# RMS norms split between ScalarE's squares and VectorE's scaling, and head norms by logarithm and exponential, in a two-block transformer kernel

**Trace summary.** How to read it: one execution, slowest core, us unless ns; L and a number is a source line. 1 busy time by engine, 2 the same in 40 slices (tenths; PEclk the granted TensorE clock), 3 DMA queues, 4 the chain that set the end, 5 groups by cost and what they waited for, 6 DMA issues and landing times.

```text
span 3425.9 us, 38030 instructions
## 1 busy us (share of the span) xinstructions
PE 2766.0 (81%) x13522; PEld 1759.9 (51%) x13522; DVE 2400.7 (70%) x4388; ACT 1207.0 (35%) x2904; POOL 974.8 (28%) x809
## 2 busy tenths in 40 slices
PE   6997799676877775777996878766697789989898
PEld 5876468332532221234674645222242556969696
DVE  4566968878789884758687657888746764556554
ACT  3112432223334442434224133333334354543263
POOL 0003324334444453444341044554335000000000
PEclk8998999887989998888997989888898899999999
DMA  8977989899999999999997699999999663555454
GB/s 301 353 293 273 374 350 412 336 369 405 423 421 422 418 412 410 391 417 401 394 368 293 246 398 396 427 427 419 404 413 403 261 225 136 205 197 196 160 197 147
DMA packets 278320, 1155.90 MB, mean 337 GB/s; under 512 B 20127, under 2 KB 21344, under 8 KB 179392
## 3 DMA queue, kind: packets, MB, share of 16 engines
q0 software_dynamic: 113344, 813.02, 57.7%
q1 hardware_dynamic: 163064, 334.76, 26.5%
q10 hardware_dynamic: 1736, 5.90, 0.4%
HBM read 1149.48 MB, written 4.13 MB: 337 GB/s over the span
## 4 chain that ended last, share of the span: by engine, by line
PE 43%; DMA 27%; DVE 16%; issue 8%; ACT 4%; POOL 2%; SPq 0%; DVEq 0%; POOLq 0%; ACTq 0%
DMA arena<-in_peer_uv,arena 19%; PE ps L1482 8%; PE ps L1044 5%; PE ps L1046 5%; PE ps L1045 5%; PE ps L1399 4%; DVE arena L3040 3%; DMA ring<-in_w_in 2%; DVE arena L3053 2%; PE ps L1446 2%; PE ps L1502 2%; PE ps L1248 1%; PE ps L1556 1%; PE ps L1148 1%; PE ps L1311 1%
## 5 line engine op out<-in xcount | busy, mean ns | idle before, releaser
L1482 PE MATMUL ps<-arena 128*128 128x512 f32 x1996 | 1077.4, 682 | 399.8 <-ACT arena L2121 382.7
L3364 POOL DMA_INDIRECT arena<-in_peer_uv,arena x732 | 905.9, 1238 | 1263.0 <-PE ps L1482 795.5
L1482 PEld LDWEIGHTS ps<-arena 128*128 128x128 f32 x1996 | 403.0, 213 | 1003.3 <-ACT arena L2121 618.1
L3040 DVE CUSTOM_DVE_ANT_0 arena<-arena,hA 128x1024 f32<-128x1024 f32 x476 | 573.4, 1224 | 228.2 <-DMA arena<-in_peer_uv,arena 222.5
L2116 ACT ACTIVATE arena<-arena 128x1 f32<-128x1 f32 x768 | 155.4, 202 | 1353.1 <-DVE arena L3040 1351.6
L3040 DVE CUSTOM_DVE_ANT_0 arena<-arena,hB 128x1024 f32<-128x1024 f32 x256 | 310.0, 1225 | 154.3 <-DMA arena<-in_peer_uv,arena 150.4
L2507 DVE TENSOR_TENSOR w_lo<-ring,w_hi 128x1024 fp32r<-128x1024 f32 x220 | 264.9, 1223 | 146.0 <-ACT w_hi L1888 139.9
L3053 DVE SCALAR_TENSOR_TENSOR arena<-arena 128x1024 f32<-128x1024 f32 x227 | 290.8, 1281 | 32.1 <-ACT arena L2118 29.3
L1888 ACT ACTIVATE w_hi<-ring 128x1024 fp32r<-128x1024 f32 x220 | 230.5, 1058 | 205.1 <-DMA ring<-in_w_mlp_out 87.4
L1044 PE MATMUL ps<-hT_hi,w_hi 128*128 128x256 f32 x992 | 286.1, 288 | 15.1 <-DVE hT_lo L2515 14.8
L1046 PE MATMUL ps<-hT_hi,w_lo 128*128 128x256 f32 x992 | 283.1, 285 | 0.0
(11 more groups left out here) (362 smaller groups left out, 3430.8 us busy)
## 6 DMA issues: line engine op xcount, KB each, us to landing
arena<-in_w_mod SPq DMA_DIRECT2D x52, 1024.0 KB, 9.5
ring<-in_w_in SPq DMA_DIRECT2D x16, 2048.0 KB, 26.4
ring<-in_w_mlp_in SPq DMA_DIRECT2D x64, 512.0 KB, 5.4
ring<-in_w_mlp_out SPq DMA_DIRECT2D x64, 512.0 KB, 5.9
ring<-in_peer_wq SPq DMA_DIRECT2D x12, 2048.0 KB, 27.5
ring<-in_w_in SPq DMA_DIRECT2D x44, 512.0 KB, 7.5
hA<-in_w_mod SPq DMA_DIRECT2D x13, 1024.0 KB, 10.8
ring<-in_attn_w_qkv SPq DMA_DIRECT2D x24, 512.0 KB, 6.0
```

What stands on the lines that cost most here:

```text
L1482: mm = pe.matmul(ps[:, 6 + c, :], place(j)[:, 0:P], place(j)[:, D + c * CW:D + (c + 1) * CW], start=start, stop=stop)
L3040: dve.tensor_tensor_reduce(row, row, peer_buf[p][:, t, :], 1.0, 0.0, ALU.mult, ALU.add, dots[:, column(j):column(j) + 1]).then_inc(dot_don ...
L3364: pool.indirect_dma_start(place(j), None, A["peer_uv"], at).then_inc(uv_full[slot_of[j]], 16)
```

**Starting point.**

- median of 3 runs: 3426.05 us (3424.2 to 3429.56)
- the profiled execution's own time: 3427.72 us
- its span in the profile: 3425.9 us
- busy TensorE / VectorE / ScalarE / GpSimd: 2766.0 (81%) / 2400.7 (70%) / 1207.0 (35%) / 974.8 (28%) us
- chain that ended last, by engine: PE 43%, DMA 27%, DVE 16%, issue 8%, ACT 4%, POOL 2%

**Task.**

```python
def rms_norm(x, g):
    xf = x.astype(jnp.float32)
    y = xf * lax.rsqrt(jnp.mean(xf * xf, axis=-1, keepdims=True) + EPS)
    return (y * g.astype(jnp.float32)).astype(x.dtype)

def modulate(h, shift, scale):
    return h * (1 + scale) + shift

def peer_ffn(h, wq, subkeys, u, v):      # 16384 experts, 8 heads x 16 chosen for each token
...
    def block(args):
        hk, ek, gk = args
        act = jax.nn.gelu(jnp.einsum('ted,td->te', u[ek], hk), approximate=False)
        return jnp.einsum('te,ted->td', gk * act, v[ek])
...
def second_block(...):
...
        h_lat = h_lat + mod_l[2] * rms_norm_2(y_l, norm_mix_post[i])
        v_l = modulate_2(rms_norm_2(h_lat, norm_mlp_pre[i]), mod_l[3], mod_l[4])
        h_lat = h_lat + mod_l[5] * rms_norm_2(squared_relu_mlp(v_l, w_mlp_in[i], w_mlp_out[i]), norm_mlp_post[i])
```

**Patch.** Row norms: ScalarE squares and sums the rows and takes the root, while VectorE multiplies the rows with the scale; the reciprocal root and the shift follow in one instruction. Head norms: ScalarE computes exp(-0.5 ln(mean square + eps)) instead of a root, VectorE multiplies the head outputs with G before it arrives, and VectorE's reciprocal over the whole tile is gone. The post norm of the stage with an output bias (`out_stage(2)`) is arranged in the same way. A dummy activation ahead of the head norms now calls the logarithm instead of the root. A new semaphore `tile_ready` orders the squares after the rows they read.

```diff
             def norm_pieces(name, slot, turn=None):
                 yield slot
-                root(0)
+                if name == "n_x0":
+                    act.wait_ge(x_in, 16)
+                elif name == "p_x0":
+                    act.wait_ge(resid, resid_no["r_x0"] + 1)
+                elif name == "n_x1":
+                    act.wait_ge(peer_out, 4)
+                else:
+                    act.wait_ge(ctx2_in, 16)
+                root_tiles(cs if name == "n_kv" else xs)
                 yield from turn_pieces(name, hT, turn or slot + 3)
...
             def root_out(n, bank):
                 act.wait_ge(o_ms, n + 1)
-                act.activation(ORS.rearrange("p h t -> p (h t)"), ps[:, bank:bank + 2, :].rearrange("p a b -> p (a b)"),
-                               ACT.Sqrt, bias=eps[:, 0:1]).then_inc(o_root, 1)
+                ors = ORS.rearrange("p h t -> p (h t)")
+                st.do(act.activation(ors, ps[:, bank:bank + 2, :].rearrange("p a b -> p (a b)"), ACT.Ln, bias=eps[:, 0:1]))
+                st.settle()
+                act.activation(ors, ors, ACT.Exp, scale=-0.5).then_inc(o_root, 1)
 
             def square_tile(n, t, bank):
                 act.wait_ge(o_done, n + 1)
@@ -1990,16 +2002,29 @@
 
             def root_tile_out(n, t, bank):
                 act.wait_ge(o_ms, n + 1)
-                act.activation(ORS[:, :, t * P:(t + 1) * P], ps[:, bank, :].rearrange("p (h t) -> p h t", h=HEADS),
-                               ACT.Sqrt, bias=eps[:, 0:1]).then_inc(o_root, 1)
-
-            def root_tile(t):
-                roots[0] += 1
-                act.wait_ge(ms_ready, roots[0])
-                act.activation(stat[:, t:t + 1], stat[:, t:t + 1], ACT.Sqrt, bias=eps[:, 0:1]).then_inc(root_ready, 1)
-
-            def turn_tile(name, t):
-                root_tile(t)
+                ors = ORS[:, :, t * P:(t + 1) * P]
+                st.do(act.activation(ors, ps[:, bank, :].rearrange("p (h t) -> p h t", h=HEADS), ACT.Ln, bias=eps[:, 0:1]))
+                st.settle()
+                act.activation(ors, ors, ACT.Exp, scale=-0.5).then_inc(o_root, 1)
+
+            def root_tile(src, t, junk):
+                st.do(act.activation(junk, src[:, t, :], ACT.Square, accum_out=stat[:, t:t + 1]))
+                st.settle()
+                act.activation(stat[:, t:t + 1], stat[:, t:t + 1], ACT.Sqrt, scale=1.0 / D,
+                               bias=eps[:, 0:1]).then_inc(root_ready, 1)
+
+            def root_tiles(src):
+                for t in range(NT):
+                    st.do(act.activation(junk_rows[t], src[:, t, :], ACT.Square, accum_out=stat[:, t:t + 1]))
+                st.settle()
+                act.activation(stat[:, 0:NT], stat[:, 0:NT], ACT.Sqrt, scale=1.0 / D, bias=eps[:, 0:1]).then_inc(root_ready, 1)
+
+            def turn_tile(name, gate, src, t):
+                if t == 0:
+                    act.wait_ge(tile_ready, {"p_c0": 1, "p_x1": 2}[name])
+                else:
+                    act.wait_ge(resid, resid_no[gate] + 1)
+                root_tile(src, t, acc)
                 for half in range(2):
                     turn_copy(name, hT, 2 * t + half, 4 + 2 * t + half)
 
...
-                act.activation(stat[:, 15:16], eps[:, 0:1], ACT.Sqrt)
+                act.activation(stat[:, 15:16], eps[:, 0:1], ACT.Ln)
...
             def norm_tile(name, src, t, v):
 
                 hN = norm_buf[name]
+                st.do(dve.tensor_tensor(hN[:, t, :], src[:, t, :], v[:, SCALE, :], ALU.mult))
                 inverse_tile(t)
-                st.do(dve.scalar_tensor_tensor(hN[:, t, :], src[:, t, :], stat[:, t:t + 1], v[:, SCALE, :], ALU.mult, ALU.mult))
-                st.settle()
-                dve.tensor_tensor(hN[:, t, :], hN[:, t, :], v[:, SHIFT, :], ALU.add).then_inc(normed, 1)
+                dve.scalar_tensor_tensor(hN[:, t, :], hN[:, t, :], stat[:, t:t + 1], v[:, SHIFT, :], ALU.mult,
+                                         ALU.add).then_inc(normed, 1)
...
             def weigh_tile(n, t, bank):
                 ts = slice(t * P, (t + 1) * P)
+                dve.wait_ge(o_sq, n + 1)
+                st.do(dve.tensor_tensor(mixT[:, 0:4, ts], ps[:, bank, :].rearrange("p (h t) -> p h t", h=HEADS), G[:, :, ts],
+                                        ALU.mult))
+                st.settle()
                 dve.wait_ge(o_root, n + 1)
-                st.do(dve.reciprocal(ORS[:, :, ts], ORS[:, :, ts]))
-                st.settle()
-                st.do(dve.tensor_tensor(ORS[:, :, ts], ORS[:, :, ts], G[:, :, ts], ALU.mult))
-                st.settle()
-                dve.tensor_tensor(mixT[:, 0:4, ts], ps[:, bank, :].rearrange("p (h t) -> p h t", h=HEADS), ORS[:, :, ts],
-                                  ALU.mult).then_inc(mix_ready, 1)
+                dve.tensor_tensor(mixT[:, 0:4, ts], mixT[:, 0:4, ts], ORS[:, :, ts], ALU.mult).then_inc(mix_ready, 1)
...
+                    st.do(dve.tensor_tensor(hN[:, t, :], src[:, t, :], vec[:, SCALE, :], ALU.mult))
                 st.settle()
 
             def norm_shift(name):
                 hN = norm_buf[name]
+                inverse(0)
                 for t in range(NT):
-                    dve.tensor_tensor(hN[:, t, :], hN[:, t, :], vec[:, SHIFT, :], ALU.add).then_inc(normed, 1)
+                    dve.scalar_tensor_tensor(hN[:, t, :], hN[:, t, :], stat[:, t:t + 1], vec[:, SHIFT, :], ALU.mult,
+                                             ALU.add).then_inc(normed, 1)
                 dve.wait_ge(normed, NT * (norm_no[name] + 1))
                 dve.sem_inc(vec_used, 1)
...
             def norm_pieces(name, src, slot):
-                yield slot
+                yield slot + 1
                 if name == "n_x0":
                     dve.wait_ge(x_in, 16)
-                squares(src, 0, norm_buf[name])
-                yield slot + 1
-                inverse(0)
                 norm_scale(name, src)
                 yield slot + 2
                 norm_shift(name)
...
+                    st.do(dve.tensor_tensor(halves_of(hA[:, t, :]), y_tile(k, t), halves_of(post_row[GAIN]), ALU.mult))
                 dve.wait_ge(y_root, NT * k + t + 1)
                 st.do(dve.reciprocal(stat[:, 2 + t:3 + t], stat[:, 2 + t:3 + t]))
                 st.settle()
+                if k == 2:
+                    dve.scalar_tensor_tensor(xs[:, t, :], hA[:, t, :], stat[:, 2 + t:3 + t], xs[:, t, :], ALU.mult,
+                                             ALU.add).then_inc(x_ready, 1)
+                    return
                 ins = dve.scalar_tensor_tensor(halves_of(hA[:, t, :]), y_tile(k, t), stat[:, 2 + t:3 + t],
                                                halves_of(post_row[GAIN]), ALU.mult, ALU.mult)
-                if k != 2:
-                    ins.then_inc(bank_free, 1)
-                    dve.wait_ge(bank_free, L.e0 + t + 3)
-                else:
-                    st.do(ins)
-                    st.settle()
+                ins.then_inc(bank_free, 1)
+                dve.wait_ge(bank_free, L.e0 + t + 3)
                 dve.tensor_tensor(xs[:, t, :], xs[:, t, :], hA[:, t, :], ALU.add).then_inc(x_ready, 1)
 
             def next_norm_tile(k, t):
-                name = STAGES[k][2]
+                dve.wait_ge(x_ready, NT * k + t + 1)
+                st.do(dve.tensor_tensor(hA[:, t, :], xs[:, t, :], vec[:, SCALE, :], ALU.mult))
                 dve.wait_ge(x_root, NT * k + t + 1)
                 st.do(dve.reciprocal(stat[:, t:t + 1], stat[:, t:t + 1]))
                 st.settle()
-                st.do(dve.scalar_tensor_tensor(hA[:, t, :], xs[:, t, :], stat[:, t:t + 1], vec[:, SCALE, :], ALU.mult, ALU.mult))
-                st.settle()
-                dve.tensor_tensor(hA[:, t, :], hA[:, t, :], vec[:, SHIFT, :], ALU.add).then_inc(normed, 1)
+                dve.scalar_tensor_tensor(hA[:, t, :], hA[:, t, :], stat[:, t:t + 1], vec[:, SHIFT, :], ALU.mult,
+                                         ALU.add).then_inc(normed, 1)
 
...
             def weigh_out(m, n):
                 dve.wait_ge(bank_free, L_in[m].e0 + 7 + 3)
+                mixed = mixT[:, 0:4, :].rearrange("p h t -> p (h t)")
+                dve.wait_ge(o_sq, n + 1)
+                st.do(dve.tensor_tensor(mixed, ps[:, 4:6, :].rearrange("p a b -> p (a b)"), flat(G), ALU.mult))
+                st.settle()
                 dve.wait_ge(o_root, n + 1)
-                st.do(dve.reciprocal(flat(ORS), flat(ORS)))
-                st.settle()
-                st.do(dve.tensor_tensor(flat(ORS), flat(ORS), flat(G), ALU.mult))
-                st.settle()
-                dve.tensor_tensor(mixT[:, 0:4, :].rearrange("p h t -> p (h t)"),
-                                  ps[:, 4:6, :].rearrange("p a b -> p (a b)"), flat(ORS), ALU.mult).then_inc(mix_ready, 1)
...
             def final_tile(t):
+                st.do(dve.tensor_tensor(hA[:, t, :], xs[:, t, :], final_row, ALU.mult))
                 inverse_tile(t)
```

(77 more changed lines are left out.)

**After the run.** About level: a run takes 0.3% less time than it did.

The changed kernel takes 3419.78 us in the median (3409.26 to 3425.81, 20 runs), the kernel before 3429.57 us (3421.33 to 3439.34, 20 runs). The ratio is 0.997, with a 95% interval of 0.996 to 0.998: about 10 us faster, with 7 to 14 us inside the interval. The forecast was 14 us less.

The account below looks back on a forecast made before the run. The prediction saw short serial VectorE-ScalarE norm stages, where TensorE waits, and the long expert-gather stretch as bounding. Gains 6.6 + 3 + 5 + 1 = 15.6 us, minus 1.6, gave 14 us less: 3412 us, range 3402 to 3422 us.

Parts of the forecast that it names:

- 1.6 us taken off for ScalarE's squares and loads among the gathers: Among the gathers' coefficients: ScalarE's added squares and table loads cost 1.6 us, reducing the summed gain of 15.6 us.
- Mixer 0's reciprocal: Before mixer 0's first output projection: reciprocal gone and one product less, about 3.3 us less.
- Mixer 2's reciprocal: Before mixer 2's first output projection: the 3.37 us reciprocal gone and one product less, about 3.3 us less.
- Logarithm and exponential: In the head norms: a tile's root (0.70 us) becomes logarithm plus exponential, about 1.45 us.
- Mixer 1: Mixer 1's head norm: VectorE loses a 6.55 us reciprocal, but gathers share the stretch; counted as 3 us less.
- The output stages: Stages 0, 1, 2 and the bias stage's post norm: scaling beside square and root, 1.25 us each, 5 us less.
- The entries to the experts: Norms before the experts: VectorE's 1.22 us square saved, ScalarE's 1.28 us table load between square and root; counted 0.
- The handovers: Norms around the handover to attention: 1 us less.
- The rival, ScalarE's squares holding up the gathers: Gather stretch: squares (about 2.5 us per two tiles) delay coefficients, slots come free later; about 3434 us, slower 0.05.

Follow-up runs that it names:

- the stages' part alone: The kernel before with the new order of the bias stage's post norm and of the next norm in three output stages; ratio 1.0002 (0.9991 to 1.0013).

**Why the prediction was right in the time and off in its terms.**

The change makes the kernel about 10 us faster (ratio 0.997, 0.996 to 0.998), and 14 us had been forecast. The main cause is the shortening of chains that TensorE waits for, in two parts. The head norms without VectorE's reciprocal give about 4.5 us: put alone into the kernel before they ran at 0.9987 (0.9978 to 0.9996), and in every trace with them mixer 1 is 3.9 to 4.0 us shorter and mixer 2 is 1.1 us shorter, in none without them. The row norms with ScalarE's squares beside VectorE's scaling give the rest: alone they ran at 0.9976 (0.9962 to 0.999). That this part too comes from chains is read from the traces and not shown by a run of its own.

The time fell inside the forecast range of 3402 to 3422 us, and that is partly luck. The forecast of 3412 us started from a median of 3 runs, 3426.05 us; over 20 runs the kernel before took 3429.57 us. And the terms were off both ways: about 7.5 us too much in mixer 0, mixer 2 and the output stages, about 1.3 us too little in mixer 1 and at the handover to attention, and 1.6 us taken off for ScalarE's squares and loads among the gathers, whose cost is in the 3.9 us of mixer 1 and was not seen elsewhere. What the traces place, 1.1 + 3.9 + 3 + 1.4, is 9.4 us.

Term by term:

- **Mixer 0's reciprocal was counted as 3.3 us and gave nothing.** The step that failed is the assumption that TensorE waited there for the head norm. Its first output projection waits for weights: the transfer is issued at 214.9 us and lands 17.4 us later, at 232.3, and the matmuls start at 232.40 in the kernel before, though the head norm was ready at 230.8. The chain of waits calls that wait "issue", which hid it. After the change the head norm was ready at 228.3, the weights landed at 231.9, and the matmuls started at 231.95.
- **Mixer 2's reciprocal was counted as 3.3 us and gave 1.1.** What failed is again the wait: TensorE has 3.6 us of modulation products in its queue ahead of the projection. Before, they ran hidden in the wait for VectorE, and TensorE stood still for only 1.06 us behind them; now they are on the chain themselves.
- **Logarithm and exponential were taken to share one table.** They don't here: the changed kernel's ScalarE loads a table (1.28 us) ahead of each, so the step of the prediction that priced the two at 1.45 us together left out a load. The Trainium skill, page "ScalarE: Activation LUTs", section "Table sets: the hidden batching unit", says that one set holds both and one load serves; in this kernel's trace the loads alternate, and the trace decides. At mixer 1 this and the second activation keep ScalarE away from the gathers' coefficients for 6.1 us and not 3.7. VectorE waits for them 4.18 us instead of 1.81, and that took 2.4 us back of the 6.55.
- **Mixer 1 was counted as 3 us and gave 3.9.** The direction of the argument, that part of the 6.55 us is lost, held, but not for the reason given. The gathers took nothing back that can be seen; ScalarE's 2.4 us did.
- **The output stages were counted as 5 us and their chains got 3 us shorter** (0.6, 0.6 and 1.8). In each, VectorE's fixed order has two low parts of tile 0 (what the rounded high parts of its transposed rows leave over, 1.28 us) ahead of tile 1's new scaling, so the scaling starts late and doesn't run beside the square. With the low parts moved behind the norm, the norm ended 0.7 us sooner and the stage no sooner, at a ratio of 0.9972 (0.996 to 0.9983): VectorE has hardly an idle moment there. With the stages' part alone the kernel took 1.0002 (0.9991 to 1.0013) of the time before, so even the 3 us aren't shown at the end.
- **The entries to the experts were counted as 0, paid back by the root's table load between square and root.** This held: TensorE's pause ahead of the norm's transposes at the entry to experts 2 was 2.8 us before the change and 2.7 after it for the first tile, 6.6 and 6.4 for the second; at the entry to experts 0 it was 10.3 and 10.1 for the second tile, and there was none for the first. With a dummy root ahead of the waits of six such norms (four at the two entries, one at the second layer's context, one at the handover to attention), so that the load is done before the squares, the chain was 1.0 to 1.3 us shorter at five of the six, and the kernel ran at 0.9955 (0.9943 to 0.9967), about 5 us less than the changed one. The parts alone add up to 13 us and the whole gives 10, which the intervals allow; one load is a part of it, since with the root left in the head norms its table is still there at the first tile of the entry to experts 2.
- **The handovers were counted as 1 us.** The one to attention is 1.4 us shorter on the chain (17.9 us to 16.5 from the split of the weights to the first projection matmul).
- **The rival, ScalarE's squares holding up the gathers, fell.** With the squares of the four norms woven into the gathers moved to ScalarE alone, the kernel ran at 0.9995 (0.9983 to 1.0006). No gain was measured either, though 9.8 us of VectorE's work went away; the interval allows up to 6 us.

What stays open: of the row norms' 8 us (3 to 13 by the interval), the traces place about 3 us in the stages, 1.4 to 2 at the handover to attention and 2.9 at the entry to experts 2, the last with the root's table still loaded and half of it through the granted clock. How much of it each gives at the end is finer than these intervals.

**What to carry to other kernels.**

Before a wait is counted as gained, ask what else the waiting engine has ahead of it: a transfer that lands a moment later, or work of its own that ran hidden in the wait. A chain that names "issue" names nothing, and the landing of the transfers must be looked up. Moving a function to ScalarE can cost a table load as well (1.28 us here), and the load falls where the order of functions puts it: a dummy activation ahead of the wait, calling the function that the path needs next, took five of them off TensorE's path here and gave about 5 us.

**What the runs showed of the hardware that had not been expected.**

- **After a shorter pause the clock stayed up, but not for good.** At the entry to experts 2 TensorE stood still for 2.7 to 2.8 us ahead of the norm's transposes in six of the eight traces. In all six the granted clock fell to its lower level (1.2 GHz) for part of the 64 matmuls behind them, which took 9.0 to 10.4 us; in the changed kernel it was 9.19 us at 0.80 on average. In the two traces with the new norm and no load between its square and root, the pause was 1.5 us and the matmuls took 7.43 us, in the one with the root's table loaded ahead at a clock of 1.00 (2.4 GHz). But in this one the clock fell among the next 232 matmuls, to 0.88 on average against 1.00 in the changed kernel, and they kept TensorE busy for 23.59 us instead of 20.62. Of the 3.9 us gained at the first tile 1.2 us were left at the end of the entry, about one load. So what is read from one group of matmuls is not what the kernel gains.
- **A change of table took 1.3 us in the middle of ScalarE's work.** The Trainium skill, page "ScalarE: Activation LUTs", section "What ACT_TABLE_LOAD costs", puts a switch at about 2.66 us, a load of 1283 ns and a drain of about 1380 ns. Here the load was 1.28 us, but from the end of the logarithm to the start of the exponential it was only 1.32 us (645.67 to 646.99), so no such drain is seen in this trace.
- **A wait for a transfer among the gathers came and went by chance.** TensorE waited 3.6 us for a transfer of `w_in`, up to 494.5 us, in the kernel before, 3.2 us with the low parts moved and not at all in the changed kernel, though the last two don't differ there. Between these last two the stretch from 489 to 506 us differs by 5.1 us. That is half of the whole effect, and a reason to compare stretches and ratios of many runs instead of two spans.
